# The output projection of the second block: split products replaced by plain fp32 products, in pieces

### What is the reference?

```python
u = rmsnorm_2(h, mix_norm_w[l])
p = u @ w_in[l]
o_dn = deltanet_group(p[..., :DN_COLS], ...)      # chunked gated delta rule, width 1024
o_rw = rwkv7_group(p[..., DN_COLS:], ...)         # wkv7 recurrence, width 1024, in two halves of 512
h = h + jnp.concatenate([o_dn, o_rw], axis=-1) @ w_out[l]
h = h + memory_cross_attention(rmsnorm_2(h, xa_norm_w[l]), rmsnorm_2(mem, mem_norm_w[l]),
                               xa_wq[l], xa_wk[l], xa_wv[l], xa_wo[l])
h = h + squared_relu_mlp(rmsnorm_2(h, ffn_norm_w[l]), ffn_w1[l], ffn_w2[l])
```

### What was edited?

All 16 slots of the output projection are multiplied as plain fp32 products, one in place of three, directly on the weights as they landed and on unsplit activations (`YT`); nothing casts or subtracts for them any more. 12 slots instead of 8 lie within the rwkv stage: the 8 of the delta rule's rows and the 4 of the first rwkv half. They are issued in pieces (`out_pieces`; a piece is one product of 128x128 by 512 columns, 8 in a slot), some of them between the steps of the recurrence and around the group norm. The 4 slots of the second half come after the stage. The memory rows' squares, weighting and diagonal are made in the first half. Additions to `X` become 6 in the stage and 4 after it. The host gives `w_out` in another order of slots.

```diff
-          ("out2", 2), ("xk", 1), ("xv", 1), ("xq", 1), ("xo", 1), ("ffn", 2 * FB)]
+          ("out2", 0), ("xk", 1), ("xv", 1), ("xq", 1), ("xo", 1), ("ffn", 2 * FB)]
...
-        OLO = [sb(f"o_low{i}", 4096 + 4096 * i, 2048, F22) for i in range(2)]
-        OHI = [sb(f"o_high{i}", 6144 + 4096 * i, 2048, F22) for i in range(2)]
-        OH1, OL1 = sb("o_first_high", AR0, 2048, F22), sb("o_first_low", AR0 + 4096, 2048, F22)
-        YH, YL = sb("y_high", AR0 + 6144, 2048, F22), sb("y_low", AR0 + 8192, 2048, F22)
+        OW = ring[0:2] + [sb(f"o_late{i}", AR0 + 2048 * i, 2048)[:, :].rearrange("p (k n) -> p k n", k=4) for i in range(2)]
...
-        MEMX = av(16384, NT, D)
+        MEMX = sb("mem_rows", 8192, NT * D)[:, :].rearrange("p (t d) -> p t d", t=NT)
...
+        FINAL = (2, 3, 0, 1)
+
+        def o_buffer(q):
+
+            return q % 2 if q < 14 else q - 12
+
+        def o_loads(q):
+
+            return q // 2 + 1 if q < 14 else 1
+
+        def o_bank(q):
+
+            return PP[:, :, 0 if q >= 8 and q % 2 == 0 else 1, :]
+
         def stage2_loads(sp, slots, two_layer):
             for name, groups in (("dn", 8), ("small", 1), ("rw", 6)):
                 slots(name, SLOT0[name], groups, width=4 * 272 if name == "small" else 2048)
             sp.wait_ge(ev["split_low"], SLOT0["out2"])
-            for q in range(8):
-                if q >= 2:
-                    sp.wait_ge(ev["o2_used"], q - 1)
-                sp.dma_start(flat(ring[2 * (q % 2)]), a["out2a"][q]).then_inc(ev[f"o2_full{q % 2}"], 16)
+            def o_load(q):
+
+                sp.dma_start(flat(OW[o_buffer(q)]), a["out2"][q]).then_inc(ev[f"o2_full{o_buffer(q)}"], 16)
+
+            o_load(0)
+            o_load(1)
+            for t in range(NT):
+                sp.dma_start(MEMX[:, t, :], a["mem"][t * P:(t + 1) * P, :]).then_inc(ev["mem_in"], 16)
+            for q in range(2, 12):
+                sp.wait_ge(ev["o2_used"], q - 1)
+                o_load(q)
+            sp.wait_ge(ev["gram_out"], 32)
+            o_load(14)
+            sp.wait_ge(ev["inv_new"], 42)
+            o_load(15)
+            for q in (12, 13):
+                sp.wait_ge(ev["o2_used"], q - 1)
+                o_load(q)
             for s in range(4):
-                sp.wait_ge(ev["o2_used"], 7 + s // 2)
-                sp.dma_start(flat(ring[s]), a["out2"][s]).then_inc(slot_full[s], 16)
-            for s in range(4):
-                sp.wait_ge(ev["split_low"], SLOT0["out2"] + s + 1)
-                sp.dma_start(flat(ring[s]), a["out2"][4 + s]).then_inc(slot_full[s], 16)
-            for name in ("xk", "xv", "xq", "xo"):
...
                 if hf == 0:
-                    out_low(4)
-                    out_low(5)
+                    pool.wait_ge(ev["mem_w_in"], 16)
+                    pool.wait_ge(ev["squared"], 2 + 8 + 16 + 2)
+                    for t in range(NT):
+                        o.tell(nc.gpsimd.tensor_tensor(MEMX[:, t, :], MEMX[:, t, :], MEMW, ALU.mult), ev["mem_weighted"])
...
-            highs("out2", 0, (2,))
             roots()
-            act.wait_ge(ev["yt_low"], 2)
-            highs("out2", 0, (3,))
-            act.wait_ge(ev["mem_in"], 32)
-            squares(MEMX, slice(0, D), av(20480, NT, D), [SS[:, t:t + 1] for t in range(NT)])
-            act.wait_ge(ev["squared"], o.n[id(ev["squared"])])
-            o.tell(nc.scalar.activation(RS, SS, ACT.Sqrt, scale=1.0 / D, bias=EPSC), ev["norm_root"])
-            highs("out2", 1, (0,))
+            rows(4, (0, 1, 2), MXH)
             x_squares(0)
-            highs("out2", 1, (1,))
-            rows(4, (0, 1), MXH)
+            rows(4, (3, 4, 5), MXH)
             x_squares(1)
-            highs("out2", 1, (2,))
-            rows(4, (2, 3), MXH)
-            highs("out2", 1, (3,))
-            rows(4, (4, 5), MXH)
+            rows(4, (6, 7), MXH)
+            act.wait_ge(ev["lora_mm"], 6)
+            highs("xk", 0, (0,))
             x_squares(2)
-            highs("xk", 0, (0,))
-            rows(4, (6, 7), MXH)
+            act.wait_ge(ev["o2_used"], 16)
             highs("xk", 0, (1,))
...
-                for n in range(4):
-                    act.wait_ge(ev["turned"], 32 + n + 1)
-                    nc.scalar.mul(y[:, 4 * (n % 2):4 * (n % 2) + 4, (n // 2) * P:(n // 2 + 1) * P],
-                                  PQ[:, n % 2, :].rearrange("p (n t) -> p n t", n=4), col2("dnw")).then_inc(ev["y_high"], 1)
+                for t in range(NT):
+                    act.wait_ge(ev["turned"], 32 + 2 * t + 1)
+                    nc.scalar.mul(YT[:, 0:4, t * P:(t + 1) * P], PQ[:, 0, :].rearrange("p (n t) -> p n t", n=4),
...
-                out_high(act, 4)
-                out_high(act, 5)
-            else:
-                act.wait_ge(ev["o2_used"], 8)
-                high(SLOT0["out2"], 0)
-                act.wait_ge(ev["inv_new"], 42)
-                act.wait_ge(slot_full[1], 4 * (SLOT0["out2"] + 1) + 12)
-                nc.scalar.copy(OH1[:, :], flat(ring[1])).then_inc(ev["split_high"], 1)
+                act.wait_ge(ev["mem_in"], 32)
+                for t in range(NT):
+                    o.done(nc.scalar.activation(av(0, D), MEMX[:, t, :], ACT.Square, accum_out=SS[:, t:t + 1]), ev["squared"])
...
-            if hf == 1:
-                nc.scalar.copy(XTH[:, 8:12, :], YT[:, 8:12, :]).then_inc(ev["yt_high"], 1)
+            if hf == 0:
+                o.tell(nc.scalar.activation(RS, SS, ACT.Sqrt, scale=1.0 / D, bias=EPSC), ev["norm_root"])
...
-            turn_out_y(YL, YH, col2("dnw"))
+            for t in range(NT):
+                dve.wait_ge(ev["turned"], 32 + 2 * t + 2)
+                o.tell(v.tensor_scalar(YT[:, 4:8, t * P:(t + 1) * P], PQ[:, 1, :].rearrange("p (n t) -> p n t", n=4),
+                                       col2("dnw"), None, ALU.mult), ev["y_second"])
             for hf in range(2):
-                rw_dve(dve, o, v, hf, low)
-            dve.wait_ge(ev["yt_high"], 2)
-            o.done(v.tensor_tensor(XTL[:, 12:16, :], YT[:, 12:16, :], XTH[:, 12:16, :].bitcast(F32), ALU.subtract), ev["yt_low"])
-            lows("out2", 0, (2, 3))
-            add_pair("out2", 0, 2)
+                rw_dve(dve, o, v, hf, diagonal)
+
+            def final_add(i):
+
+                dve.wait_ge(ev["o2_used"], 13 + i)
+                cols = slice(BLK * FINAL[i], BLK * (FINAL[i] + 1))
+                for t in range(NT):
+                    ins = v.tensor_tensor(X[:, t, cols], X[:, t, cols], o_bank(12 + i)[:, t], ALU.add)
+                freed(ins)
+            final_add(0)
...
-            def out_add(g):
-
-                dve.wait_ge(ev["o2_used"], 2 * g + 2)
-                cols = slice(BLK * g, BLK * (g + 1))
-                o.tell(v.tensor_tensor(X[:, :, cols], X[:, :, cols], PP[:, g % 2], ALU.add), ev["o2_added"])
+            def out_add(q, j):
+
+                dve.wait_ge(ev["o2_used"], q + 1)
+                cols = slice(BLK * j, BLK * (j + 1))
+                for t in range(NT):
+                    ins = v.tensor_tensor(X[:, t, cols], X[:, t, cols], o_bank(q)[:, t], ALU.add)
+                o.tell(ins, ev["o2_added"])
 
             R, K, V = (RKVS[hf][:, w] for w in range(3))
...
+            if hf == 1:
+                out_add(5, 2)
...
-            out_add(2 * hf)
+            out_add((1, 7)[hf], (0, 3)[hf])
...
-            out_add(2 * hf + 1)
+            if hf == 0:
+                out_add(3, 1)
+            else:
+                out_add(8, 0)
+                out_add(9, 1)
             inverse_dve(dve, o, v, 1 + hf, RTI, RTT)
-            if hf == 1:
-                low(SLOT0["out2"], 0)
...
-            if hf == 1:
-                dve.wait_ge(ev["split_high"], SLOT0["out2"] + 2)
-                v.tensor_tensor(OL1[:, :], flat(ring[1]), OH1[:, :].bitcast(F32), ALU.subtract).then_inc(ev["split_low"], 1)
...
-            for i in range(8):
-                j, s = i // 2, i % 2
-                if s == 0:
-                    pe.wait_ge(ev["dve_free"], DVE0["out2"] + max(j - 1, 0))
...
-                if i == 3:
+            pe.wait_ge(ev["rw_done"], 2)
+            for i in range(4):
+                if i >= 2:
+                    pe.wait_ge(ev["dve_free"], DVE0["out2"] + i - 1)
+                out_pieces(pe, mm, 12 + i, 0, 8)
+                if i == 0:
                     pe.wait_ge(ev["diag"], 4)
                     pe.wait_ge(ev["mem_weighted"], 2)
-                if 3 <= i < 7:
-                    turned_rows(4, MEMX, (2 * i - 6, 2 * i - 5))
+                if i < 3:
+                    turned_rows(4, MEMX, ((0, 1, 2), (3, 4, 5), (6, 7))[i])
...
-        def out_slot(pe, mm, q):
-
-            g, b = q // 2, q % 2
-            if b == 0 and g >= 2:
-                pe.wait_ge(ev["o2_added"], g - 1)
-            pe.wait_ge(ev["o2_low"], q + 1)
...
+        def out_pieces(pe, mm, q, first, n):
+
+            kt0 = 4 * (q % 2) if q < 8 else 8 if q < 12 else 12
```

(211 more changed lines are left out.)

8 lines of the change are left out of this document (1 added, 7 removed).

### What did one profiled run look like?

How to read it: one execution, slowest core, us unless ns; L and a number is a source line. 1 busy time by engine, 2 the same in 40 slices (tenths; PEclk the granted TensorE clock), 3 DMA queues, 4 the chain that set the end, 5 groups by cost and what they waited for, 6 DMA issues and landing times.

```text
span 3871.3 us, 52424 instructions
## 1 busy us (share of the span) xinstructions
PE 3602.2 (93%) x21522; PEld 3193.3 (82%) x21522; DVE 2361.2 (61%) x2607; ACT 1507.8 (39%) x1293; POOL 123.7 (3%) x120
## 2 busy tenths in 40 slices
PE   8997799999999999999999999876868989999998
PEld 8986599999988888888888999864757878888887
DVE  3544546977767775666667663366475456666666
ACT  3333333345534333333334343334332344333333
POOL 2000000000000000000000000011111000000000
PEclk8998899999999999999999999987887999999999
DMA  4551345556676775556565454301013435555553
GB/s 177 174 195 66 120 163 172 203 187 219 224 268 234 244 248 202 200 198 205 200 204 190 153 170 168 121 1 44 24 65 114 169 120 188 191 187 192 185 193 142
DMA packets 122890, 650.39 MB, mean 168 GB/s; under 512 B 10736, under 2 KB 43888, under 8 KB 49552
## 3 DMA queue, kind: packets, MB, share of 16 engines
q1 hardware_dynamic: 116224, 620.20, 46.1%
q0 software_dynamic: 6544, 28.44, 2.0%
HBM read 620.81 MB, written 27.79 MB: 168 GB/s over the span
## 4 chain that ended last, share of the span: by engine, by line
PE 87%; DVE 9%; ACT 2%; issue 1%; DMA 0%; ACTq 0%; DVEq 0%; SPq 0%; PEldq 0%
PE pairs L2443 20%; PE pairs L2444 19%; PE pairs L2445 19%; PE quad L2488 12%; PE quad L2489 6%; DVE w_low L2188 2%; PE quad L2529 1%; PE quad L3012 1%; PE pairs L2614 1%; DVE arena L2081 1%; ACT w_high L1197 0%; PE quad L2596 0%; PE quad L2854 0%; PE quad L2901 0%; PE quad L2935 0%
## 5 line engine op out<-in xcount | busy, mean ns | idle before, releaser
L2188 DVE TENSOR_TENSOR w_low<-ring,w_high 128x2048 fp32r<-128x2048 f32 (+1 forms) x547 | 1252.6, 2291 | 931.3 <-ACT w_high L1197 930.8
L1197 ACT CAST w_high<-ring 128x2048 fp32r<-128x2048 f32 (+1 forms) x547 | 1039.7, 1901 | 1737.2 <-PE pairs L2445 1275.5
L2443 PE MATMUL pairs<-x_t,w_high 128*128 128x256 f32 x2592 | 743.9, 287 | 19.9 <-DVE w_low L2188 11.3
L2444 PE MATMUL pairs<-x_t,w_high 128*128 128x256 f32 x2592 | 737.3, 284 | 0.0
L2445 PE MATMUL pairs<-x_t,w_low 128*128 128x256 f32 x2592 | 737.2, 284 | 0.0
L2488 PE MATMUL quad<-x_t,w_high 128*128 128x512 f32 x1984 | 703.4, 399 | 9.9 <-DVE w_low L2188 9.9
L2443 PE MATMUL pairs<-w_high,act_high 128*128 128x512 f32 x1568 | 612.1, 390 | 5.4 <-ACT arena L759 3.5
L2444 PE MATMUL pairs<-w_low,act_high 128*128 128x512 f32 x1568 | 611.4, 390 | 0.0
L2445 PE MATMUL pairs<-w_high,act_low 128*128 128x512 f32 x1568 | 611.0, 390 | 0.0
L2489 PE MATMUL quad<-x_t,w_low 128*128 128x256 f32 x1984 | 557.6, 281 | 0.0
L2443 PEld LDWEIGHTS pairs<-x_t,w_high 128*128 128x128 f32 x2592 | 501.7, 194 | 22.6 <-DVE w_low L2188 11.8
(11 more groups left out here) (548 smaller groups left out, 3159.6 us busy)
## 6 DMA issues: line engine op xcount, KB each, us to landing
ring<-pu SPq DMA_DIRECT2D x128, 1024.0 KB, 4.9
ring<-pv SPq DMA_DIRECT2D x128, 1024.0 KB, 4.8
ring<-f SPq DMA_DIRECT2D x128, 1024.0 KB, 4.8
ring<-win SPq DMA_DIRECT2D x48, 1024.0 KB, 4.8
ring<-dn SPq DMA_DIRECT2D x32, 1024.0 KB, 4.8
ring<-rw SPq DMA_DIRECT2D x24, 1024.0 KB, 4.7
ring<-wout SPq DMA_DIRECT2D x16, 1024.0 KB, 4.8
ring<-wq SPq DMA_DIRECT2D x16, 1024.0 KB, 4.8
```

The source lines that it names most:

```text
L1197: nc.scalar.copy(WH[s % 2][:, 0:w], flat(ring[s])[:, 0:w]).then_inc(ev["split_high"], 1)
L2188: v.tensor_tensor(WL[s % 2][:, 0:w], flat(ring[s])[:, 0:w], WH[s % 2][:, 0:w].bitcast(F32), ALU.subtract).then_inc(ev["split_low"], 1)
L2443: mm(out, stat[0], mov[0], start=start, stop=False, skip_group_check=True)
L2444: mm(out, stat[0], mov[1], start=False, stop=False, skip_group_check=True)
```

### What were the times without the change?

| what | value |
|---|---|
| time, median of 3 runs | 3873.78 us (3871.59 to 3874.62) |
| profiled execution: time, span | 3873.07 us, 3871.3 us |
| TensorE busy | 3602.2 us, 93% of the span |
| VectorE busy | 2361.2 us, 61% |
| ScalarE busy | 1507.8 us, 39% |
| GpSimd busy | 123.7 us, 3% |
| TensorE clock granted, mean | 0.955 of full speed |

### What did the forecast say?

The stage from 2634 to 3008 us was taken as bound by VectorE-TensorE hand-offs, the rest by TensorE. Tail minus 21, stage path minus 11, clock and pieces minus 3: summed as minus 35, 3839 us, range 3819 to 3858.

### Did it help?

The edit saved 1.5% of the run time.

The changed kernel takes 3816.61 us (median of 4 runs, 3814.41 to 3820.12) against 3874.2 us before (3871.59 to 3874.78): ratio 0.9853, 95% interval 0.9836 to 0.9871, or 57.6 us less. I forecast 3839 us with a range of 3819 to 3858. The profiled execution (3820.12 us, the slowest of the four; span 3818.4 us) is 52.9 us shorter in span than that of before (3871.3 us). In the experiments one execution of 4580.14 us, at a mean granted clock of 0.736 where its nine neighbours had 0.956 to 0.959, is a slow one and is not compared with the others.

A forecast was written before the change was run, and what follows sets the result against it.

The forecast's parts named there:

- the term of minus 3 us: Second recurrence, clock 0.56: dense pieces may raise the clock, but may outlast their waits; minus 3 us for both together.
- The price of the pieces: Ten pieces between recurrence steps whose waits are only about 0.85 us; at half clock a piece takes 1.8 us.
- The weight split ahead of the second recurrence: No weight split ahead of the second half's recurrence any more: minus 4.2 us on the path.
- Half a slot instead of a whole one ahead of the key norm's spreading: Both halves, before the key norm's spreading: half a slot of output projection instead of a whole one, minus 4 us.
- The tail: After the rwkv stage: 4 slots (28.5), turned memory rows (7.1) and bubbles (1.5), 37 us instead of 58.3: minus 21.
- The small terms: Inside the stage: no split of y and no group-norm weight subtraction, minus 4 us; extra additions, plus 1.5.
- No split of the delta rule's output and no weight subtraction in the group norm: Inside the stage: no split of y and no weight subtraction in the group norm, together minus 4 us.
- The extra additions: Additions before the last inverse in the stage, forecast to cost plus 1.5 us.
- The feared slower case: Clock stays at half, 96 moved pieces cost 1.8 us each, most TensorE work outgrows the waits: 3912 us; slower, chance 0.03.

### Why was the prediction wrong?

The direction was right and the size was not: the change brought 57.6 us where 35 were forecast, outside the range. The step that failed is the clock: the term of minus 3 us for what the pieces would do to it.

**The main cause: TensorE's granted clock in the two recurrences.** I had seen in the trace that it was only 0.56 around the second one, and took 3 us for "a higher clock" and "pieces that outlast their waits" together. Measured, the first recurrence went from 34.97 us at clock 0.64 to 24.29 us at 1.00, the second from 40.17 us at 0.54 to 25.74 us at 0.93: 25.1 us, where the forecast had 7 for all in them (3 for the clock and the pieces, 4.2 for a removed weight split that was worth about 1). At the upper level, 2.4 GHz, the same 8 products take 1.94 us instead of 3.68. Two runs from opposite sides show that the pieces between the steps do it. The changed kernel without those ten 512-column products took 3846.26 us, 29.7 us more with less work, its recurrences 39.3 and 34.5 us at clocks 0.53 and 0.65. The kernel before with ten thrown-away 512-column products at the same places and nothing else took 3850.28 us, 23.9 us less than before, its recurrences 24.29 and 25.15 us at clock 1.00. And with the ten pieces moved behind the recurrences, the same arithmetic took 3851.93 us, 35.3 us more than the changed kernel.

**The price of the pieces was overrated.** I feared up to 1.8 us for each in a wait of 0.85. Nine of the ten ran at the upper level and took 0.86 to 0.91 us in waits of about 0.84, at most 0.07 us more each. The first of the second recurrence came before the clock had risen and took 1.81 us, the price feared.

**The weight split ahead of the second recurrence was overrated.** I took its whole 4.2 us as a gain. Most of it ran beside TensorE's products: it held VectorE's first copy of that recurrence until 2897.77 us, where the products ahead of the copy ended at 2896.7, so about 1 us was on the path. With the split still there and the clock up by thrown-away products, that recurrence took 25.15 us.

**Half a slot instead of a whole one ahead of the key norm's spreading** was forecast at minus 4 in both halves together; those two steps lost 8.2 us. Of these, 2.0 and 2.9 us are the low-rank products ahead of it, which ran at a higher clock (5.72 to 3.71 us and 6.67 to 3.73); the remaining 3.3 us are the forecast's. What raised the clock at these products is open in part. In the first half no piece stands ahead of them, and they took 3.71 us as well in both variants of the changed kernel that had no pieces in the recurrences, so it is another part of the change; which one wasn't tested. In the second half pieces around the group norm stand just ahead; with the pieces of the recurrences left out the products took 5.34 us, with those pieces moved to just ahead 3.73.

**The tail was right within 2.4 us.** For the stretch from the stage's end to the first product on the memory rows I forecast 37 us instead of 58.3, and it took 39.4. A slot took 6.87 us against 7.1 estimated, but the first one 8.83, and the last add and the memory rows' last low part held that first product back for 2.8 us instead of 1.5. That fewer slots and the norm's wait make the difference is read from the trace; no run took them apart.

**The small terms were near in size, not all in cause.** No split of the delta rule's output and no weight subtraction in the group norm was forecast at minus 4. The group norm lost 2.2 us in the second half. The turning of the delta rule's output ahead of the stage took 2.74 us instead of 4.30; but in this pair of profiles the changed kernel reached that point 1.6 us later, so that it adds nothing to the 52.9 us. The extra additions were forecast at plus 1.5. The steps from the key norm's spreading to the recurrence became 2.3 us longer in the second half, but 1.4 of these are the first 8 products of the inverse, 3.48 us instead of 2.05, at clock 0.56 instead of 1.00. The kernel before with thrown-away products has none of the additions, and there these steps were 2.8 us longer than before.

**The feared slower case didn't come near.** Nearly all of the extra TensorE time fell into waits: the steps that took up three and a half plain slots in each half (24 us of TensorE time) in place of three and of two split ones changed by -0.9 and +2.3 us.

### What carries over to other kernels?

In a stage of short products and hand-offs, compare the granted clock of each window with its busy share before costing anything. If the clock is well below 1, the durations in the rows are those of the lower level, and a change that puts independent, wide products into the waits can shorten the dependent work itself, here from 3.68 to 1.94 us for 8 products; a kernel with thrown-away products at those places measures this for the price of one run. Place such work between the dependent steps and not behind them: here the place alone of ten products was worth 35 us (by the traces 24.5 in the recurrences and 11 in the group norms, which the pieces then outlasted, less 3.8 elsewhere). A product that costs more in isolation (plain fp32 6.9 us a slot against 5.5 split) can still be the better one, if it needs no preparation and fills idle time.

### What did the runs show of the hardware?

Waits of only about 0.84 us, with TensorE busy for 88% of the window by the records (30.61 of 34.97 us), went with a granted clock of 0.64; without the pieces in the changed kernel the figures were 34.91 of 39.27 us and 0.53. Between those waits stood products of 64 and of 128 columns and their weight loads. A high busy share is therefore no sign of the upper level: within the first recurrence of the kernel before, TensorE was busy for all 6.00 us from 2769.10 to 2775.10, at clock 0.50.

With the waits of the kernel before filled, the mean clock of its first recurrence was 0.64 with nothing in them, 0.77 with products of 128 columns, and 1.00 with products of 512.

The Trainium skill, "TensorE: Matmul & The Clock Gate", section "What's actually happening", says that throttling is the default state and that activity releases it; its two levels, 1.2 and 2.4 GHz, agree with the rows, where a pair of records took 0.43 or 0.22 us. Its section "A second HAM failure mode: psum-queue depth-cycling" tells of another kind of kernel, with bf16 products of 512 columns, whose frequent short idle times between groups of products make the clock swing between the levels. The first recurrence of the kernel before swings too:

```profile
2757.64 0.41 PE quad L2941 x2
2758.05 0.22 PE quad L2942 x2
...
2769.10 0.43 PE quad L2936 x2
```
